# Three raw tiles ahead of the norm in both conditioned FFNs, and modulation blocks on GpSimd's queue

### Which function is being tuned?

```python
def rmsnorm(x, g):
    xf = x.astype(jnp.float32)
    y = xf * lax.rsqrt(jnp.mean(xf * xf, axis=-1, keepdims=True) + EPS)
    return (y * g.astype(jnp.float32)).astype(x.dtype)
def ada_modulation(cond, w, b):
    m = jax.nn.silu(cond) @ w + b
    return jnp.split(m, 6, axis=-1)
def modulate(x, g, shift, scale):
    return rmsnorm(x, g) * (1 + scale[..., None, :]) + shift[..., None, :]
def conv_ffn(h, w_up, conv_w, conv_b, w_down):
    u = depthwise_conv3(h @ w_up, conv_w, conv_b)
    a, g = jnp.split(u, 2, axis=-1)
    return (jax.nn.silu(g) * a) @ w_down
# in block i
        x = x + g1[:, None, :] * o
        x = x + g2[:, None, :] * conv_ffn(modulate(x, norm_ffn[i], sh2, sc2),
                                          ffn_w_up[i], ffn_conv_w[i], ffn_conv_b[i], ffn_w_down[i])
        if not last:
            xc = xc + cg1 * oc
            xc = xc + cg2 * conv_ffn(modulate(xc, norm_ffn[i], csh2, csc2),
                                     ffn_w_up[i], ffn_conv_w[i], ffn_conv_b[i], ffn_w_down[i])
```

### What was edited?

In the two conditioned FFNs the residual before also makes raw rows (x times the norm's gain) with the modulation's shift as two extra columns. The first three up tiles run on them; the sum of squares is put behind row 6 of the first. VectorE multiplies their results by the root into SBUF, and ScalarE adds the shift's product to them ahead of the convolution. Tiles from the fourth on run on normed rows, which are made meanwhile in another place. The 48 later modulation blocks are begun by GpSimd's queue, one for each block reduced, and no longer by SyncE's between the weights. The diff, cut:

```diff
+        def raw_rows(at, c_at, shift_at, mod, gain):
+
+            return dict(part=lambda k, lo, s: r_(at(k, lo) + (0 if s is SEG_X else c_at), seg_n(s)),
+                        row=lambda k, lo: lambda a, n: r_(at(k, lo) + a, n),
+                        shift=lambda k, lo: r_(at(k, lo) + shift_at, 2),
+                        mod=lambda k: MOD[:, mod + 2 * k:mod + 2 * k + 2] if c_at else MOD[:, mod + 2 * k:mod + 2 * k + 1].broadcast_to([P, 2]),
+                        gain=lambda k, s: GAIN[:, (2 * gain + (s is SEG_C)) * 8 + k:(2 * gain + (s is SEG_C)) * 8 + k + 1])
+
+        DOWN_ROWS = raw_rows(lambda k, lo: DOWN(8 * lo + k), NX + 2, NX, 96, 2)
+        UP_ROWS = {ALL: raw_rows(lambda k, lo: RAW_WIDE(8 * lo + k), NX, NT, 48, 1),
+                   ONLY_X: raw_rows(lambda k, lo: 22528 + (8 * lo + k) * 640, None, NX, 144, 3)}
...
+        def raw_tile(segs, j):
+
+            if segs is ALL:
+                a = (FFN_T[0] + j + 2) % 4 * 1024 + 128
+                return PSF[:, a:a + WIDE]
+            return PSF[:, j * 1024 + 256:j * 1024 + 258 + NX]
+
+        def raw_taken_to(segs, j):
+            return (T[:, 4], T[:, 5], SQSUM)[j][:, 0:width(segs)]
...
-                held = 4 if b < MIX_BLOCKS else 2
-                if b >= held and not MIX_BLOCKS <= b < MIX_BLOCKS + held:
-                    sp.wait_ge(sems["mod_made"], FIRST + b - held + 1)
-                sp.dma_start(ada_block(b), A["ada"][b]).then_inc(*C.out(f"block_in{b % held}" if b < MIX_BLOCKS else f"late_in{b % 2}", 16))
+                if b >= 4:
+                    sp.wait_ge(sems["mod_made"], FIRST + b - 3)
...
-                if 0 <= t - FFN_T[0] - FFN_LEAD < FFN_BLOCKS:
-                    load_block(MIX_BLOCKS + t - FFN_T[0] - FFN_LEAD)
...
+            pool.wait_ge(sems["lin_done"], FFN_T[0] + 2)
+            for b in range(MIX_BLOCKS, MIX_BLOCKS + FFN_BLOCKS):
+                if b >= MIX_BLOCKS + 2:
+                    pool.wait_ge(sems["mod_made"], FIRST + b - 1)
+                pool.dma_start(ada_block(b), A["ada"][b]).then_inc(*C.out(f"late_in{b % 2}", 16))
...
-                    norm_sum(segs)
-                    linear(2, segs, hi, lo, "free_v", 4, progress("h_done", 8))
+                    shifted, rows = SHIFTED if segs is ALL else SHIFTED_X, UP_ROWS[segs]
+                    linear(1, shifted, raw_of(rows, 0), raw_of(rows, 1), "free_v", 4, progress("raw_done", 8),
+                           between=lambda k: norm_sum(segs, raw_sum(segs)) if k == 6 else None)
+                    linear(1, shifted, raw_of(rows, 0), raw_of(rows, 1), "free_v", 4)
+                    linear(1, shifted, raw_of(rows, 0), raw_of(rows, 1), "free_v", 4)
+                    base = C.n["up_taken"]
+                    C.n["up_taken"] += FIRST_RAW
+                    for n, count in enumerate((0, 1, 2, 3) if segs is ALL else (0, 0, 3, 3)):
+                        freed = (sems["up_taken"], base + count) if count else ()
+                        linear(1, segs, hi, lo, "free_v", 4, progress("h_done", 8) if n == 0 else None, upper=upper, freed=freed)
                 for half in range(2):
-                    for m in range((1 if raw else 2) * (half == 0), 2 * FH):
-                        linear(1, segs, hi, lo, "free_v", 4)
+                    for m in range((1 if raw else FIRST_RAW + 4) * (half == 0), 2 * FH):
+                        linear(1, segs, hi, lo, "free_v", 4, upper=upper)
...
+            def up_norm(segs, shift):
+
+                t, nt = C.n["lin_done"], width(segs)
+                load_set(LN_EXP_SET)
+                split_to(t + 2)
+                act.wait_ge(*C.next("sum_done"))
+                inverse_root(T[:, 2, 0:nt], raw_sum(segs), D, "rs_made")
+                for k in range(DT):
+                    act.wait_ge(*C.next("t_made"))
+                    for s in segs:
+                        to = wide_of(0)(k, s[0], seg_n(s)) if segs is ALL else hi_of(NX)(k, s[0], seg_n(s))
+                        step(to, T[:, (0, 1, 3)[k % 3], s[0]:s[1]], ACT.Identity,
+                             "h_hi" if s is segs[-1] else "act_own", bias=shift(k, s))
+                    if k in (2, 5, 7):
+                        split_to(t + {2: 3, 5: 4, 7: 5}[k])
...
+            def raw_high(m, segs, rows):
+
+                for s in segs:
+                    step(rows["part"](m, 0, s), X[:, m, s[0]:s[1]], ACT.Identity,
+                         "act_own" if rows["shift"] or s is not segs[-1] else "raw_hi", scale=rows["gain"](m, s), bias=v_("zero"))
+                if rows["shift"]:
+                    step(rows["shift"](m, 0), rows["mod"](m), ACT.Copy, "raw_hi")
...
+                        if kind == 1 and half == 0 and i < 3:
+                            split_to(t + 3)
                         if t == FFN_T[0] + 3:
                             silu_rows(1)
                         if kind == 1 or part == 0:
+                            src = SCALED[i % 2] if raw else up_at(t, segs)
                             if raw:
                                 act.wait_ge(*C.next("raw_scaled"))
+                            elif half == 0 and 2 * i + part < FIRST_RAW:
+                                src = raw_taken_to(segs, 2 * i + part)
+                                act.wait_ge(*C.next("up_taken"))
+                                if i == part == 0:
+                                    act.wait_ge(sems["h_done"], (3 if segs is ALL else 4) * DT)
+                                for s in segs:
+                                    of = raw_shift(2 * i + part)
+                                    step(src[:, s[0]:s[1]], src[:, s[0]:s[1]], ACT.Identity, "act_own",
+                                         bias=of[:, 1:2] if s is SEG_C else of[:, 0:1])
                             else:
                                 act.wait_ge(*C.at("lin_done"))
-                            step(T[:, part, 0:nt], SCALED[i % 2] if raw else lin_at(t, segs, 4), ACT.Identity, "u_made",
+                            step(T[:, part, 0:nt], src, ACT.Identity, "u_made",
+                                 after=C.at("act_own") if half == 0 and 2 * i + part < FIRST_RAW and kind == 1 else None,
                                  scale=conv_col(kind, l, 1, part, half, i), bias=bias_col(kind, l, part, half, i))
...
-            def norm(segs, gain, shift):
+            def up_norm(segs, gain, shift):
 
                 t, nt = C.n["lin_done"], width(segs)
                 wait(dve, C.at("dve_own"))
+                split_to(t + 2)
                 dve.wait_ge(*C.next("rs_made"))
 
                 def scaled(k):
                     for s in segs:
                         step(stt, "t_made" if s is segs[-1] else "dve_own", T[:, (0, 1, 3)[k % 3], s[0]:s[1]], X[:, k, s[0]:s[1]],
                              gain(k, s), T[:, 2, s[0]:s[1]], ALU.mult, ALU.mult)
+
+                def taken(j):
+                    src = raw_tile(segs, j)
+                    dve.wait_ge(sems["lin_done"], t + j + 1)
+                    step(cp, "dve_own", raw_shift(j), src[:, nt:nt + 2])
+                    step(tt, "up_taken", halves(raw_taken_to(segs, j)), halves(src[:, 0:nt]), halves(T[:, 2, 0:nt]), ALU.mult)
+
                 scaled(0)
                 for k in range(DT):
                     if k + 1 < DT:
                         scaled(k + 1)
                     dve.wait_ge(*C.next("h_hi"))
                     for s in segs:
-                        step(stt, "h_done" if s is segs[-1] else "dve_own", r_(8 * nt + k * nt + s[0], seg_n(s)),
-                             T[:, (0, 1, 3)[k % 3], s[0]:s[1]], shift(k, s), r_(k * nt + s[0], seg_n(s)).bitcast(F32),
-                             ALU.add, ALU.subtract)
+                        hi, lo = [wide_of(n)(k, s[0], seg_n(s)) if segs is ALL else (hi_of, lo_of)[n](NX)(k, s[0], seg_n(s)) for n in range(2)]
+                        step(stt, "h_done" if s is segs[-1] else "dve_own", lo,
+                             T[:, (0, 1, 3)[k % 3], s[0]:s[1]], shift(k, s), hi.bitcast(F32), ALU.add, ALU.subtract)
+                    if k == 2:
+                        taken(0)
+                        split_to(t + 3)
                     if k == 3:
-                        split_to(t + 2)
-
-            def raw_low(m, gain, segs=ONLY_X):
+                        taken(1)
+                split_to(t + 4)
+                taken(2)
+                split_to(t + 5)
+
+            def raw_low(m, rows, segs):
 
                 dve.wait_ge(*C.next("raw_hi"))
-                if segs is ALL:
-                    if m == 0:
-                        dve.wait_ge(*C.next("shift_hi"))
-                        step(tt, "dve_own", down_shifts(1), MOD[:, 96:112].rearrange("p (k s) -> p k s", s=2), down_shifts(0).bitcast(F32),
-                             ALU.subtract)
-                    for s in ALL:
-                        step(stt, "raw_done" if s is SEG_C else "dve_own", down_row(m, 1, s), X[:, m, s[0]:s[1]], gain(m, s),
```

(129 more changed lines are left out.)

8 lines of the change are left out of this document (1 added, 7 removed).

### Where does the old version spend its time?

How to read it: one execution, slowest core, us unless ns; L and a number is a source line. 1 busy time by engine, 2 the same in 40 slices (tenths; PEclk the granted TensorE clock), 3 DMA queues, 4 the chain that set the end, 5 groups by cost and what they waited for, 6 DMA issues and landing times.

```text
span 2912.5 us, 37020 instructions
## 1 busy us (share of the span) xinstructions
PE 2842.4 (98%) x14358; PEld 2390.5 (82%) x14358; DVE 1731.6 (59%) x2590; ACT 1190.1 (41%) x1790; POOL 33.7 (1%) x67
## 2 busy tenths in 40 slices
PE   8999989999999998999999999999999999999999
PEld 6998789999999966787888876578888765688887
DVE  5756747654774454446536558866355488765463
ACT  4225634321333384434424445653233455643231
POOL 0000000000000000000000010000000010000000
PEclk9999999999999999999999999999999999999999
DMA  7531023333341210012223231122323321123223
GB/s 289 194 118 30 1 69 131 130 125 100 129 133 64 65 59 29 1 62 86 99 91 101 98 109 66 36 73 94 101 94 101 102 88 48 44 94 103 93 95 108
DMA packets 74350, 266.17 MB, mean 91 GB/s; under 512 B 8912, under 2 KB 12496, under 8 KB 72896
## 3 DMA queue, kind: packets, MB, share of 16 engines
q1 hardware_dynamic: 71136, 255.48, 26.1%
q0 software_dynamic: 3040, 8.33, 0.8%
HBM read 253.55 MB, written 2.10 MB: 88 GB/s over the span
## 4 chain that ended last, share of the span: by engine, by line
PE 86%; DVE 6%; issue 4%; ACT 3%; DMA 0%; SPq 0%; ACTq 0%; DVEq 0%
PE psum L688 75%; DVE arena L1779 2%; ACT temps L1280 2%; DVE row_stats L1779 2%; PE psum L1017 2%; PE psum L1225 1%; PE psum L1163 1%; PE psum L1025 1%; PE psum L1045 1%; ACT arena L1280 1%; DVE temps L1779 0%; PE psum L1145 0%; PE psum L1095 0%; DVE square_sum L1779 0%; PE psum L1212 0%
## 5 line engine op out<-in xcount | busy, mean ns | idle before, releaser
L688 PE MATMUL psum<-arena_r,w_hi 128*128 128x512 f32 (+2 forms) x7688 | 2076.3, 369 | 11.8 <-DVE arena_r L1779 11.3
L688 PEld LDWEIGHTS psum<-arena_r,w_hi 128*128 128x128 f32 x7688 | 1390.1, 188 | 233.3 <-issue 71.8
L688 PE MATMUL psum<-arena_r,w_lo 128*128 128x512 f32 (+3 forms) x3844 | 1260.5, 364 | 0.0
L688 PEld LDWEIGHTS psum<-arena_r,w_lo 128*128 128x128 f32 x3844 | 709.3, 188 | 83.3
L1779 DVE TENSOR_TENSOR w_lo<-w_raw,w_hi 128x1024 fp32r<-128x1024 f32 (+4 forms) x383 | 456.5, 1192 | 530.5 <-ACT w_hi L1280 528.9
L1280 ACT ACTIVATE w_hi<-w_raw 128x1024 fp32r<-128x1024 f32 (+4 forms) x383 | 393.7, 1029 | 572.0 <-DMA w_raw<-in_weights 571.8
L1779 DVE SCALAR_TENSOR_TENSOR temps<-psum,vectors,temps 128x511 f32<-128x511 f32 (+1 forms) x264 | 162.0, 656 | 63.6 <-ACT temps L1280 61.5
L1280 ACT ACTIVATE temps<-temps 128x512 f32<-128x512 f32 (+2 forms) x202 | 132.3, 657 | 140.2 <-DVE temps L1779 138.1
L1280 ACT ACTIVATE arena<-psum 128x768 f32<-128x768 f32 (+1 forms) x126 | 91.0, 728 | 164.9 <-PE psum L688 57.8
L1280 ACT ACTIVATE arena_r<-temps 128x512 fp32r<-128x512 f32 (+1 forms) x103 | 70.7, 687 | 143.2 <-DVE temps L1779 143.2
L1779 DVE TENSOR_TENSOR arena_r<-temps,arena_r 128x512 fp32r<-128x512 f32 (+1 forms) x103 | 78.2, 759 | 78.7 <-ACT arena_r L1280 78.7
(11 more groups left out here) (196 smaller groups left out, 2022.5 us busy)
## 6 DMA issues: line engine op xcount, KB each, us to landing
w_raw<-in_weights SPq DMA_DIRECT2D x259, 512.0 KB, 3.3
w_raw<-in_weights SPq DMA_DIRECT2D x64, 704.0 KB, 4.1
arena<-in_ada SPq DMA_DIRECT2D x56, 512.0 KB, 3.6
modulation_weights<-in_ada SPq DMA_DIRECT2D x24, 512.0 KB, 3.6
arena<-in_ada_first SPq DMA_DIRECT2D x8, 1024.0 KB, 19.1
w_raw<-in_weights SPq DMA_DIRECT2D x32, 256.0 KB, 2.6
modulation_weights<-arena POOLq DMA_DIRECT2D x60, 128.0 KB, 1.9
X<-in_xt SPq DMA_DIRECT2D x8, 384.0 KB, 6.8
```

The costliest lines, as they stand in the source:

```text
L688: last = mm(lin_at(t, segs, slots, upper)[:, s:s + m], w[:, c], x(k, s, m), start=(k == 0 and a == 0), stop=(k == n_k - 1 and a == 2))
```

### How fast was the old version?

| what | before |
|---|---|
| median of 3 runs | 2914.5 us (2914.2 to 2916.29) |
| the profiled execution | 2914.27 us, span 2912.5 us |
| PE busy | 2842.4 us, 98% of the span |
| DVE busy | 1731.6 us, 59% |
| ACT busy | 1190.1 us, 41% |
| chain that ended last | PE 86%, DVE 6%, issue 4%, ACT 3% |

### Did it help?

The kernel now needs 0.57% less time.

The kernel after takes 2897.75 us (median of 4 runs, 2897.2 to 2899.24) against 2914.35 us before (2913.17 to 2916.29): 16.6 us less, ratio 0.9943 with a 95% interval of 0.9931 to 0.9955. The forecast was 2898.5 us.

A forecast was written before the change was run, and what follows sets the result against it. TensorE was taken to bound the kernel where the change acts. Gains of 11.4 and 7.2 us at the entries, less 1.1 for narrower tiles, sum to 17.5 us; less 1.5 for waits, 2898.5 us, range 2894 to 2906.

The forecast's parts named there:

- The terms: Both conditioned FFN entries: 11.4 us gained at the first, 7.2 at the second, less 1.1 for narrower tiles; sum 17.5 us.
- the stops: TensorE at the FFN entries, waiting for sum, root and first normed row: 12.1 us in the first, 7.3 in the second.
- the sum of squares that stays: What remains on TensorE at each entry: 2.6 us on 768 columns, 1.7 us on 512.
- the three narrower-cut tiles of the second FFN: Raw tiles run in halves of 256 and 258 columns: 5.8 us a tile against 5.45, 1.1 us added.
- The slow restart: TensorE's matmuls after each stop: 36 take 1.9 us too much in the first FFN, 66 take 1.6 in the second.
- The 1.5 us of waits: Over both entries: VectorE's nearly 20 us for eight normed rows, plus evictions and weight splits, gives back 1.5 us.
- the queue move: Modulation blocks on GpSimd's queue: each has a tile of time; no price given.
- the strongest way to a loss: VectorE stays four tiles behind, late blocks hold it; TensorE waits about 0.5 us over 48 tiles: 2922 us; slower 0.04.

### Why was the prediction right on the time, and where its steps missed?

**The main cause.** Before, TensorE's layer matmuls stood still for 12.1 and 7.3 us at the entries of the two conditioned FFNs, until the sum of squares (4.5 and 2.0 us of TensorE's own work within that), the root and the first normed row were there. Three tiles on raw rows (unnormed, x times the gain) fill this time; the root is multiplied into their results. The time fell by 16.6 us, 11.0 us in the first FFN with the residual before it and 5.6 us in the second, and no stop is left at the entries. With two raw tiles in place of three the kernel took 2907.16 us, 9.4 us more, because TensorE again waited for normed rows, 3.0 us in the first FFN and 2.2 in the second, and ran slow behind the waits: what counts is that the raw tiles cover the making of the eight rows.

**The terms were right within half a microsecond for each FFN.** The prediction counted as gain the stops and the slow restarts behind them, less the sum of squares that stays (2.6 and 1.7 us, measured 2.58 and 1.72) and less the three narrower-cut tiles of the second FFN (forecast at 1.1 us more, measured at 0.9). That gave 11.4 and 6.1 us; 11.0 and 5.6 came. For the 0.9: 102 matmuls in 12.25 us are 5.8 us a tile, against 5.45 of the uncut form.

**The slow restart was rightly counted, but it is not the clock alone.** The prediction counted 3.5 us for matmuls that came slowly after the stops, and the sum in which it stands came out; the term by itself was not measured. The granted clock was 0.56 in the first 4 us after the first stop, a mixture of the levels 1.2 and 2.4 GHz. The Trainium skill's page "TensorE: Matmul & The Clock Gate", section "What's actually happening", says that the throttled state is the idle default and that activity releases it; the trace agrees, with a clock of 1.00 through the entry once matmuls fill it. But with the stops of the kernel before filled with matmuls whose results nobody reads, and the clock full, the restart ran ahead only to wait for VectorE's rows, and the time was 2910.79 us, 3.5 us less than before, of which a part may belong to the first sum of squares, which took 2.86 us in place of 4.49. Raw tiles remove both limits, since they need neither.

**The 1.5 us of waits did not come.** The prediction charged 1.5 us because it took VectorE's 20 us for eight wide rows, and more work beside them, as a little too slow for the 17 us of raw tiles and the 8 of the first normed tile. In the two FFNs TensorE waited 0.3 us, once, for weights in the second, and for no row. The prediction had added the mean durations of a row's four instructions, 2.46 us; but the instructions follow each other faster than they last, a pair of 0.75 and 0.48 us every 1.06 us, so that the rows come at 2.1 us each where VectorE is undisturbed, the first at 431.7 us and the last at 448.8. TensorE asks for the first only after 102 raw matmuls of the 106 that took 18.73 us from 426.33 on, so at 444.4, and then for one every 1.04 us, so for the last at 451.7. The margin is about 3 us. With its wait counted the second FFN is still 0.2 us short of the forecast 6.1. In the first, 0.3 of the missing 0.4 us are in those 106 matmuls, 0.177 us each against 0.174 before; why is not shown.

**Part of the closeness is luck.** The gain by terms was 0.6 us too high and the charge for waits 1.2 us too high; the two misses point opposite ways and leave 0.6. And the forecast held only because the queue move, which it did not price, took away a loss that it did not see.

**The step that failed: the queue move as a side matter.** The change also moved the loads of 48 modulation blocks from SyncE's queue, where they stood between the weight loads, to GpSimd's. The prediction said only that the blocks there have a tile of time each, and gave the move no price. Alone it has none: with the blocks moved and no raw tiles the kernel took 2914.79 us, no difference. But with the raw tiles and the blocks left on SyncE's queue it took 2911.75 us, so without the move 14.0 of the 16.6 us are lost. In that run VectorE frees the first block's buffer at 474.8 us; SyncE's queue begins its next block only then, and every weight load stands behind that block. In the kernel before the block began at nearly the same time, 472.6 us, but TensorE was not yet so far: the queue stood there for 9.4 us, and with the raw tiles for 21.0. TensorE waited 3.2 and 4.9 us for weights, and its granted clock fell to 0.77 in the 15 us around the first wait and to 0.54 in the 6 us from the end of the second.

The prediction named as the strongest way to a loss that late blocks hold VectorE, at 0.5 us of TensorE's time a tile. VectorE's backlog behind TensorE was real, but it struck elsewhere: through SyncE's queue and the weights, in two waits. That it does not strike in the kernel after is the queue move's doing. But the move is not the only cure. With raw tiles and each block two tiles later on SyncE's queue, so that the weights already asked for last until VectorE frees a buffer, the kernel took 2897.71 us without these loads on GpSimd's queue. So the cause is a wait in an ordered queue, not the capacity of the queue. The Trainium skill's page "Trainium Kernel Development and Optimization", section "Key Constraints", says that transfers begun by SyncE, ScalarE and GpSimd share the same DMA engines, and that issuing from several only saves issue time. The equal times of these two kernels agree for the transfers; the 14 us show that a second issuer also takes a load's wait out of the way of the loads behind it.

### What carries over to other kernels?

Where a layer follows a norm, some tiles on unnormed rows with the root on their results hide the norm; count them by the time that all normed rows take, not the first, and by the pace at which the next tile asks for them. Such a change moves one engine ahead of the others, and what they still have to do then comes late for it: look for every queue that waits for one of those others, and for what stands behind the wait. Either take the waiting load to another issuer or put it later; both gave the same time here.

### What did the runs show of the hardware that was not expected?

The price of the first sum of squares differed between two profiled executions, with nothing changed in it. In the kernel before it took 4.49 us (granted clock 0.63); with only the modulation blocks moved to GpSimd's queue it took 1.56 + 1.30 = 2.86 us, after the same wait of about 2.1 us (clock 1.00). The stop was 10.4 us there (415.41 to 425.85) and not 12.1. The slow restart that followed was longer, 18 matmuls in 5.4 us against 4.9, with 0.50 of the clock in the first 4.15 us, so that 1.1 of the 1.7 us were left at the end of the first FFN; these two executions took 2913.06 and 2914.27 us. The medians of the two kernels are the same. Whether the moved blocks or chance made the difference in the clock is not shown.

With the raw tiles and the blocks on SyncE's queue, two weight waits of 8.2 us in sum cost 13.7 us: the 18 matmuls behind each took 5.8 and 5.5 us in place of 3.1. Shorter waits were followed by such matmuls too: with two raw tiles, 16 took 5.7 us in place of 2.8 behind a wait of 1.8 us that came soon after one of 1.2. A weight wait is to be priced with the slow matmuls around it, not by its idle time.
